# Sums of squares behind the two output projections: one product with ones for the first token block instead of eight

## The chip, the cores and the metric

The kernel runs on all 8 cores of one Trainium2 chip, one program per core, with no traffic between the cores. Two cores carry a sample of the denoising step (1024 latent tokens each), the other six carry context prompts (up to four prompts of 256 tokens each). The metric is device time in microseconds (us) of the slowest core, and smaller is better. Each core has five engines with instruction queues of their own: TensorE (PE in the profile, with its weight loads as PEld), VectorE (DVE), ScalarE (ACT), GpSimd (POOL) and SyncE (SP). They meet only through semaphores.

## The reference, cut to what matters

Two layers; each adds three residual branches to x (1024 tokens by 1024 channels on a core), and each branch begins with an RMS norm over the channels.

```python
def rms_norm(x, g):
    xf = x.astype(jnp.float32)
    y = xf * lax.rsqrt(jnp.mean(xf * xf, axis=-1, keepdims=True) + EPS)
    return (y * g.astype(jnp.float32)).astype(x.dtype)

hh = modulate(rms_norm(x, g[0]), mod[:, 0], mod[:, 1])
x = x + 0.5 * mod[:, 2][:, None, :] * swiglu(hh, ffn1_gate, ffn1_up, ffn1_down)
hh = modulate(rms_norm(x, g[1]), mod[:, 3], mod[:, 4])
y = mix_ab(hh, ...)       # even layer: attention and RG-LRU, then @ w_out_ab
y = fourier_mix(hh, ...)  # odd layer: 2-D DFT, then @ w_out_c
x = x + mod[:, 5][:, None, :] * y
hh = modulate(rms_norm(x, g[2]), mod[:, 6], mod[:, 7])
x = x + 0.5 * mod[:, 8][:, None, :] * swiglu(hh, ffn2_gate, ffn2_up, ffn2_down)
```

The change is in the mean of squares of the third norm of each layer, which reads the x that the output projection (`@ w_out_ab`, `@ w_out_c`) has just updated.

## The kernel before

**Tiling.** Channels lie on the 128 partitions, tokens on the free axis. `X[:, t, c, :]` holds 128 channels (chunk c of 8) of 512 tokens (token block t of 2) in f32; `H[:, c, ...]` is the normed and modulated input of a branch in bf16. Every large product is a series of 128x128 weights against 512 tokens, summed in a PSUM bank.

**Program.** The order is written out by hand for each engine: setup, `ffn(0)`, `mixer0`, `ffn(1)`, `ffn(2)`, `mixer1`, `ffn(3)`. Nothing is scheduled at run time; an engine waits at the head of its queue for a semaphore to reach a count. `mixer0` and `mixer1` end in `out_proj(0)` and `out_proj(1)`.

**A norm.** There are 12 of them, numbered b = 2 times the norm plus t; b = 4 and 5 lie behind the first output projection, b = 10 and 11 behind the second. The steps of a norm are:

- ScalarE squares a chunk of X (`square`, line 821 in the profile, as all activations).
- TensorE multiplies by a matrix of ones (`ONESB`), which sums over the 128 partitions and puts the sum on all of them. In the plain form (`ss`, line 411) it does so for each of the 8 chunks and adds them up in PSUM bank 6 or 7. The squares lie in `SQ`, bf16, with a place for each chunk.
- In the second form, for the b in the list `ADDED`, squares go to two f32 buffers `SQF` in turn, VectorE adds them up (`added`, line 1058, 7 additions over 8 chunks, the last one rounded to bf16 in `SQS`), and TensorE does one product with ones (`ss_added`, line 419). `SQF`, `SQA` and `SQS` lie in the memory of `SQ`.
- ScalarE makes the reciprocal root from the bank (`rsqrt`: a logarithm, then an exponential), VectorE multiplies X by it (`normed`, line 1058), and ScalarE scales and shifts into H (`hmod`, line 821).

**The output projection.** `out_block(l, t, d)` (line 484) is 8 products for output chunk d. VectorE adds the gated result to X (`stt` in its `out_proj`, line 1061, counted in `s_ox`). In the first token block of layer 0 the results rotate over four banks, everywhere else over two, so a block waits for the X update of the block two before it. Then ScalarE squares the chunk. In the first token block TensorE's `out_proj` follows block d with the product with ones of chunk d-2; the last two come behind blocks 0 and 1 of the second token block. Behind each block d > 1 of the second token block comes the product of chunk d-2 of norm nb+1.

ScalarE's `out_proj` makes the 8 squares of the first token block, two of the second, then `rsqrt(nb)`, then for d = 2 to 7 some `hmod` and the next square. VectorE's has the X updates, with `normed` of the first token block behind the updates d = 2 to 7 of the second. After this `ffn` starts on token block 0 with line 381, whose first eight products wait one by one for a chunk of H.

**Weights.** GpSimd's queue loads 1 MB slabs into a ring of four places (`RING`, line 1517) and the down matrices into `WD` (line 1527). A load waits until the slab that held the place has been used: for the output weights, until blocks 3 and 7 of the second token block are done.

The lines that the change and the prediction touch:

Of the kernel before, what the change touches and what calls it, by code (L numbers as in the profile page):

```python
# [169 lines left out]
def build():  # L170
# [134 lines left out]
    def gate_of(l, sub, c):  # L305
        return COEF[:, l, sub, 1, c:c + 1]
# [42 lines left out]
    DSU_RDY = 12  # L349
    NORM = {(l, sub): (l * 3 + sub) * 2 for l in range(2) for sub in range(3)}  # L350

    ADDED = (2, 3, 6, 7, 8, 9)
    SS_END = list(np.cumsum([0] + [1 if b in ADDED else 8 for b in range(12)]).tolist())

    def given_up(use):
# [15 lines left out]
    def pe_program(e):  # L371
# [32 lines left out]
        def ss(b, c):  # L404

            if c == 0 and b >= 2:
                q.wait_ge(s_rs, 2 * (b - 2) + 1)
            if c == 0 and b % 2 == 1:
                q.wait_ge(s_adad, ADA_BEFORE[b])
            q.wait_ge(s_sq, 8 * b + c + 1)  # L410
            e.matmul(PS[6 + b % 2], ONESB[:], SQ[:, c, :], start=c == 0, stop=c == 7).then_inc(s_ss, 1)

        def ss_added(b):

            q.wait_ge(s_rs, 2 * (b - 2) + 1)
            if b % 2 == 1:
                q.wait_ge(s_adad, ADA_BEFORE[b])
            q.wait_ge(s_sqa, 7 * ADDED.index(b) + 7)
            e.matmul(PS[6 + b % 2], ONESB[:], SQS, start=True, stop=True).then_inc(s_ss, 1)
# [46 lines left out]
        def out_block(l, t, d):  # L466

            o = l * 16 + t * 8 + d
            filled(("out", l, d // 4))
            if l == 1 and d == 0:  # L470
                q.wait_ge(s_fcd, 8 + 8 * (t + 1))
                q.wait_ge(s_fmid, 4 * (t + 1))
                q.wait_ge(s_xup, 48)
            if l == 0 and d == 0:
                q.wait_ge(s_aob, 14 + 2 * t)
                q.wait_ge(s_yb, 4)
            if l == 0 and t == 0:
                if d >= 4:
                    q.wait_ge(s_ox, d - 3)
            else:  # L480
                q.wait_ge(s_ox, o - 1)
            w = slab(("out", l, d // 4))
            for k in range(8):
                ins = e.matmul(PS[OUT_PS[o]], w[:, k, (d % 4) * 128:(d % 4) * 128 + 128], mixed_rows(l, k, t),  # L484
                               start=k == 0, stop=k == 7)
            ins.then_inc(s_om, 1)

        def out_proj(l):
            nb = NORM[l, 2]
            for t in range(2):  # L490
                for d in range(8):
                    if l == 1 or t == 1 or d > 0:
                        out_block(l, t, d)
                    if d > 1:
                        ss(nb + t, d - 2)
                    elif t == 1:
                        ss(nb, 6 + d)

        def xb(j, t, k0=0, k1=8):
            use = ("in", "S0" if j < 2 else "S1")  # L500
# [174 lines left out]
        def mixer0():  # L675
# [61 lines left out]
            qk_ss(5)  # L737
            attention(J_END[1], J_END[3])
            out_proj(0)

        def channel(n):
# [26 lines left out]
        def mixer1():  # L768
            b1 = NORM[1, 1] + 1
            q.wait_ge(s_h, 8 * b1)  # L770
            q.wait_ge(s_cs, 16)
            for n in range(8):
                channel(n)
                if n == 1:
                    ss_added(b1)
            q.wait_ge(s_rs, 2 * b1 + 1)
            for ls in ADA_FOU:
                ada(*ls)
            q.wait_ge(s_h, 8 * (b1 + 1))
            for n in range(8, 16):  # L780
                channel(n)
            q.wait_ge(s_ft, 32)
            q.wait_ge(s_fcd, 8)
            q.wait_ge(s_fca, 8)
            q.wait_ge(s_adad, ADA_N[ADA_FOU[-1]] + 1)
            for tb in range(2):
                middle(tb)
                for g in range(4):
                    position(tb, g)
            out_proj(1)  # L790
# [21 lines left out]
    def act_program(e):  # L812
        q = Eng(e)

        def act(out, in_, func, bias=None, scale=None):
            kw = {}
            if bias is not None:
                kw["bias"] = bias
            if scale is not None:
                kw["scale"] = scale  # L820
            return e.activation(out=out, in_=in_, func=func, **kw)  # L821

        def square(b, c, sem_x, value):
            q.wait_ge(sem_x, value)
            if b in ADDED:
                q.wait_ge(s_ss, SS_END[b] if b % 2 == 0 else SS_END[b - 1])
                q.wait_ge(s_sqa, 7 * ADDED.index(b) + (0 if c < 2 else max(1, c - 2)))
                act(SQF[c % 2], X[:, b % 2, c, :], AF.Square).then_inc(s_sq, 1)
                return
            if b > 0:  # L830
                q.wait_ge(s_ss, SS_END[b] if b - 1 in ADDED else SS_END[b - 1] + c + 1)
            act(SQ[:, c, :], X[:, b % 2, c, :], AF.Square).then_inc(s_sq, 1)
# [221 lines left out]
    def dve_program(e):  # L1054
        q = Eng(e)

        def tt_(out, in0, in1, op):
            return e.tensor_tensor(out=out, in0=in0, in1=in1, op=op)  # L1058

        def stt(out, in0, scalar, in1, op0, op1):  # L1060
            return e.scalar_tensor_tensor(out=out, in0=in0, scalar=scalar, in1=in1, op0=op0, op1=op1)  # L1061
# [69 lines left out]
        def normed(b, c0, c1_):  # L1131
            q.wait_ge(s_rs, 2 * b + 2)
            for c in range(c0, c1_):
                q.wait_ge(s_h, 8 * b + c - 2)
                tt_(TMP[(8 * b + c) % 3], X[:, b % 2, c, :], RS[b % 2], ALU.mult).then_inc(s_tm, 1)

        def added(b, c):
            n = 7 * ADDED.index(b) + c - 1
            q.wait_ge(s_sq, 8 * b + c + 1)
            q.wait_ge(s_sqa, n)  # L1140
            if c == 7:
                q.wait_ge(s_ss, SS_END[b])
            tt_(SQS if c == 7 else SQA, SQF[0] if c == 1 else SQA, SQF[c % 2], ALU.add).then_inc(s_sqa, 1)
# [57 lines left out]
        def out_proj(l):  # L1201
            nb = NORM[l, 2]
            q.wait_ge(s_coef, COEF_N[l, 1, "gate"])
            for t in range(2):
                for d in range(8):
                    q.wait_ge(s_om, l * 16 + t * 8 + d + 1)
                    stt(X[:, t, d, :], PS[OUT_PS[l * 16 + t * 8 + d]], gate_of(l, 1, d), X[:, t, d, :], ALU.mult, ALU.add).then_inc(s_ox, 1)
                    if l == 0 and t == 1 and d == 2:
                        for i in range(2):
                            q.wait_ge(s_nk[i], 64)  # L1210
                    if t == 1 and d >= 2:
                        normed(nb, *((0, 1), (1, 2), (2, 3), (3, 5), (5, 7), (7, 8))[d - 2])
# [146 lines left out]
        def mixer0():  # L1359
# [97 lines left out]
            divided(14)  # L1457
            divided(15)
            out_proj(0)

        def mixer1():
            b1 = NORM[1, 1] + 1
            q.wait_ge(s_dn, 48)
            for i in range(4):
                channel(2 * i)
                normed(b1, 2 * i, 2 * i + 2)
            for ls in ADA_FOU:
                ada(*ls)
            for n in range(8, 16, 2):
                channel(n)  # L1470
            q.wait_ge(s_fm, 16)
            for tb in range(2):
                for g in range(4):
                    q.wait_ge(s_odd, 4 * tb + g + 1)
                    even, odd = PP[g % 2][:, 0:512], ODD[g % 2]
                    tt_(H[:, g, tk(tb)], even, odd, ALU.add).then_inc(s_fcd, 1)
                    tt_(H[:, 4 + g, tk(tb)], even, odd, ALU.subtract).then_inc(s_fcd, 1)
            out_proj(1)
# [252 lines left out]
def _get_prog():  # L1731
    if not _PROG:
        _PROG[0] = build()
    return _PROG[0]
# [118 lines left out]
```

## Time and profile before

| | |
|---|---|
| time, median of 2 runs | 1309.37 us (1307.54 to 1311.2) |
| the profiled execution's own time | 1309.12 us |
| its span on the slowest core (core 1) | 1307.6 us |
| spans of the other cores | 1298.0 to 1303.8 us |
| PE busy | 1206.9 us, 92% |
| DVE busy | 557.5 us, 43% |
| ACT busy | 418.2 us, 32% |
| granted TensorE clock, mean of core 1 | 0.970 |
| output projection of layer 0 | 489.8 to 521.9 us |
| output projection of layer 1 | 1043.7 to 1074.5 us |

The span is the time from the first to the last instruction of a core. A matmul's shown duration (379 ns for 512 tokens) overlaps that of the next one; how often they follow each other is read from the chain of waits. The granted clock is the share of full speed that TensorE was given: 1.00 in both output projections of core 1.

### The profile page before, as it was taken

To read this page: it belongs to the slowest core of one execution; us is meant where nothing else is said; L and a number is where in the kernel's file an instruction comes from. 1 tells how busy PE (TensorE), PEld (TensorE's weight loads), DVE (VectorE), ACT (ScalarE), POOL (GpSimd) and SP (SyncE) were. 2 spreads that over 40 slices of the span, in tenths; PEclk is the share of its full clock that TensorE was granted. 3 is DMA by queue.
4 is the path that set the end of the run, shared out by engine and by line. 5 is a ranking of instruction groups with operands and counts; after the bars stand their busy time and mean duration, and the time that the engine had idled before them with its cause. 6 is when DMAs were issued, how large, how long until landed. Compare 5 with 4: busy or idle time off the path is not lost.

```text
span 1307.6 us, 17481 instructions; the slowest of 8 cores (1298.0 to 1307.6 us)
## 1 busy us (share of the span) xinstructions
PE 1206.9 (92%) x6414; PEld 560.8 (43%) x6414; DVE 557.5 (43%) x840; ACT 418.2 (32%) x598; POOL 118.6 (9%) x170
## 2 busy tenths in 40 slices
PE   1599999998797689999899999999997999999999
PEld 0244444444343344444344444444444444444444
DVE  1233412345985665355536434445634353422111
ACT  3351111237775865411111341111134254111100
POOL 1001000012352010001100000100000000010000
PEclk9799999999898889999999999999997999999999
DMA  9969977515524277589991059998316335993011
GB/s 184 202 109 160 169 120 112 79 14 96 108 50 87 59 124 146 90 142 151 172 157 29 1 99 156 156 169 146 68 29 171 57 67 90 156 151 67 17 57 57
DMA packets 27938, 139.75 MB, mean 107 GB/s; under 512 B 5072, under 2 KB 5328, under 8 KB 15952
## 3 DMA queue, kind: packets, MB, share of 16 engines
q0 software_dynamic: 22096, 121.12, 56.0%
q1 hardware_dynamic: 5760, 17.52, 3.8%
q8 instruction: 53, 0.87, 0.3%
q14 instruction: 29, 0.24, 0.1%
HBM read 251.33 MB, written 8.40 MB: 199 GB/s over the span
## 4 chain that ended last, share of the span: by engine, by line
PE 81%; DMA 7%; ACT 4%; DVE 3%; issue 3%; POOL 0%; DVEq 0%; ACTq 0%; POOLq 0%
PE pp L381 44%; PE pp L455 23%; DMA RING<-wgu 5%; PE pp L484 4%; DMA RING<-wada 2%; PE pp L758 2%; ACT SCR L821 2%; PE pp L645 1%; PE pp L622 1%; PE pp L554 1%; PE pp L533 1%; PE pp L508 1%; ACT H L821 1%; PE pp L391 1%; PE pp L628 1%
## 5 line engine op out<-in xcount | busy, mean ns | idle before, releaser
L381 PE MATMUL pp<-H,RING 128*128 128x512 bf16 x2880 | 633.6, 382 | 16.2 <-DMA RING<-wgu 10.2
L381 PEld LDWEIGHTS pp<-H,RING 128*128 128x128 bf16 x2880 | 281.9, 98 | 358.9 <-issue 29.3
L821 ACT ACTIVATE SCR<-pp 128x512 f32<-128x512 f32 (+1 forms) x226 | 150.6, 668 | 515.3 <-PE pp L381 468.4
L455 PE MATMUL pp<-HID,WD 128*128 128x512 bf16 x1408 | 306.3, 379 | 0.0
L1058 DVE TENSOR_TENSOR HID<-SCR,pp 128x512 bf16<-128x512 f32 x176 | 121.0, 688 | 360.1 <-PE pp L381 355.1
L455 PEld LDWEIGHTS pp<-HID,WD 128*128 128x128 bf16 x1408 | 137.2, 98 | 164.2
L1061 DVE SCALAR_TENSOR_TENSOR X<-pp,COEF,X 128x512 f32<-128x512 f32 x96 | 71.9, 751 | 215.6 <-PE pp L455 191.5
L821 ACT ACTIVATE SCR<-X 128x512 bf16<-128x512 f32 (+1 forms) x96 | 58.8, 625 | 221.8 <-DVE X L1061 187.2
L1061 DVE SCALAR_TENSOR_TENSOR SCR<-RING,SCF,SCR 128x512 f32<-128x512 bf16 x133 | 99.6, 749 | 8.7 <-DVE SCR L1061 0.5
L821 ACT ACTIVATE H<-SCR,MOD,COEF 128x512 bf16<-128x512 f32 x96 | 71.7, 805 | 20.9 <-DVE MOD L1058 14.4
L1058 DVE TENSOR_TENSOR SCR<-X,SCR 128x512 f32<-128x512 f32 x96 | 62.2, 685 | 20.9 <-ACT SCR L821 19.3
L1517 POOL DMA_DIRECT2D RING<-wgu x44 | 23.5, 534 | 389.4 <-PE pp L381 253.5
L391 PE MATMUL pp<-SC,RING 128*128 128x1 bf16 x544 | 16.4, 164 | 36.4 <-DMA RING<-wada 32.9
L1517 POOL DMA_DIRECT2D RING<-wada x36 | 20.0, 556 | 311.1 <-PE pp L381 228.4
L622 PE MATMUL pp<-RING,SB 128*128 128x256 bf16 (+1 forms) x160 | 25.1, 290 | 23.5 <-DVE HID L1343 12.2
L1058 DVE TENSOR_TENSOR SCR<-SCR 128x512 f32<-128x512 f32 (+1 forms) x61 | 41.9, 686 | 4.8 <-ACT SCR L821 2.5
L484 PE MATMUL pp<-H,RING 128*128 128x512 bf16 x160 | 39.4, 379 | 0.0
L645 PE MATMUL pp<-SCR,HID 128*128 128x256 bf16 (+1 forms) x224 | 34.1, 282 | 0.3 <-DVE HID L1058 0.3
L1527 POOL DMA_DIRECT2D WD<-wdn x44 | 23.5, 539 | 114.8 <-PE pp L455 76.1
L391 PEld LDWEIGHTS pp<-SC,RING 128*128 128x128 bf16 x544 | 16.1, 99 | 39.3 <-issue 37.7
L821 ACT ACT_TABLE_LOAD x22 | 28.2, 1283 | 13.9 <-DMA PAR<-par 3.9
L554 PE MATMUL pp<-H,RING 128*128 128x512 bf16 x128 | 32.2, 390 | 0.1
(108 smaller groups left out, 648.8 us busy)
## 6 DMA issues: line engine op xcount, KB each, us to landing
RING<-wgu POOLq DMA_DIRECT2D x44, 1024.0 KB, 14.2
RING<-wada POOLq DMA_DIRECT2D x36, 1024.0 KB, 10.6
WD<-wdn POOLq DMA_DIRECT2D x44, 512.0 KB, 16.8
RING<-win POOLq DMA_DIRECT2D x5, 1024.0 KB, 9.8
X<-xin SPq DMA_DIRECT2D x2, 2048.0 KB, 17.4
RING<-wout POOLq DMA_DIRECT2D x4, 1024.0 KB, 10.2
yout<-X SPq DMA_DIRECT2D x16, 256.0 KB, 2.1
RING<-btab POOLq DMA_DIRECT2D x4, 896.0 KB, 9.3
```

The costliest lines, as they stand in the source:

```text
L381: ins = e.matmul(out, wv[:, k, cols], H[:, k, tk(t)], start=k == 0, stop=k == 7)
L391: ins = e.matmul(PS[ADA_PS.get((l, s), 7)][:, cc:cc + 1], w[:, k, cc * 128:(cc + 1) * 128], SC[:, k:k + 1], start=k == 0, stop=k == 7)
L455: ins = e.matmul(PS[4 + g % 2], WD[:, f, d * 128:(d + 1) * 128], HID[:, f, tk(t)], start=f == 0, stop=f == NF - 1)
L484: ins = e.matmul(PS[OUT_PS[o]], w[:, k, (d % 4) * 128:(d % 4) * 128 + 128], mixed_rows(l, k, t), start=k == 0, stop=k == 7)
L554: ins = e.matmul(PS[QK_PP[u] * 2 + half], w[:, k, c0:c0 + 128], H[:, k, tk(t)], start=k == 0, stop=k == 7)
L622: e.matmul(S[:, h, a, cols], SB2[:, own, :], tb[:, h, var, e0 + cols.start:e0 + cols.stop], start=a == 0 and i == 0, stop=False)
L645: ins = e.matmul(PS[4 + ci % 2][:, h * 256 + cols.start:h * 256 + cols.stop], Vz[:, jt, j, h * 64:h * 64 + 128], EB[n % 3][:, h, a, cols], ...
L758: ins = e.matmul(PP[i % 2][:, tk(part)], AB[:, tt, g, part * 128:(part + 1) * 128], tab[:, tt, tk(tb)], start=tt == 0, stop=tt == 7)
L821: return e.activation(out=out, in_=in_, func=func, **kw)
L1058: return e.tensor_tensor(out=out, in0=in0, in1=in1, op=op)
L1061: return e.scalar_tensor_tensor(out=out, in0=in0, scalar=scalar, in1=in1, op0=op0, op1=op1)
L1517: e.dma_start(out=dst, in_=src).then_inc(s_ring[s], 16)
```

## The change

Norms b = 4 and b = 10, the first token block behind each output projection, join the list `ADDED`. TensorE then has no product with ones in the first token block, and one behind block 1 of the second. VectorE gets 7 additions per projection: `added(nb, d-1)` behind the X update of d = 2 to 7, and `added(nb, 7)` directly after the last of these. ScalarE's squares of the first token block go to the two `SQF` buffers in f32, each waiting for the addition that frees its buffer. As the second token block's squares go to `SQ`, which overlaps these buffers, the first of them now waits for the one product with ones (`square` waits for `SS_END[b]` where b-1 is in `ADDED`). The second token block keeps its eight products.

```diff
-    ADDED = (2, 3, 6, 7, 8, 9)
+    ADDED = (2, 3, 4, 6, 7, 8, 9, 10)
@@ pe_program, out_proj
                     if l == 1 or t == 1 or d > 0:
                         out_block(l, t, d)
-                    if d > 1:
+                    if t == 1 and d > 1:
                         ss(nb + t, d - 2)
-                    elif t == 1:
-                        ss(nb, 6 + d)
+                    elif t == 1 and d == 1:
+                        ss_added(nb)
@@ dve_program, out_proj
                     stt(X[:, t, d, :], PS[OUT_PS[l * 16 + t * 8 + d]], gate_of(l, 1, d), X[:, t, d, :], ALU.mult, ALU.add).then_inc(s_ox, 1)
+                    if t == 0 and d > 1:
+                        added(nb, d - 1)
+                    if t == 0 and d == 7:
+                        added(nb, 7)
                     if l == 0 and t == 1 and d == 2:
```

What `square`, `added` and `ss_added` do is unchanged:

```python
def square(b, c, sem_x, value):
    q.wait_ge(sem_x, value)
    if b in ADDED:
        q.wait_ge(s_ss, SS_END[b] if b % 2 == 0 else SS_END[b - 1])
        q.wait_ge(s_sqa, 7 * ADDED.index(b) + (0 if c < 2 else max(1, c - 2)))
        act(SQF[c % 2], X[:, b % 2, c, :], AF.Square).then_inc(s_sq, 1)
        return
    if b > 0:
        q.wait_ge(s_ss, SS_END[b] if b - 1 in ADDED else SS_END[b - 1] + c + 1)
    act(SQ[:, c, :], X[:, b % 2, c, :], AF.Square).then_inc(s_sq, 1)
```

On TensorE's queue in layer 1, from block 7 of the first token block to block 2 of the second, before (pp is PSUM, SCR holds the squares, line 484 is a block of the projection; nm_sq counts squares, x_mix counts X updates):

```order
L484 MATMUL pp<-H,RING 128x512 [waits x_mix]
L484 MATMUL pp<-H,RING 128x512 x7
L411 MATMUL pp<-SCR,ONESB 128x512 [waits nm_sq]
L484 MATMUL pp<-H,RING 128x512 [waits dft_dve,dft_mid,x_mix]
L484 MATMUL pp<-H,RING 128x512 x7
L411 MATMUL pp<-SCR,ONESB 128x512 [waits nm_sq]
L484 MATMUL pp<-H,RING 128x512 [waits x_mix]
L484 MATMUL pp<-H,RING 128x512 x7
L411 MATMUL pp<-SCR,ONESB 128x512 [waits nm_sq]
L484 MATMUL pp<-H,RING 128x512 [waits x_mix]
L484 MATMUL pp<-H,RING 128x512 x7
L411 MATMUL pp<-SCR,ONESB 128x512 [waits nm_sq]
```

The same place of the changed kernel (nm_add counts additions of squares):

```order
L484 MATMUL pp<-H,RING 128x512 [waits x_mix]
L484 MATMUL pp<-H,RING 128x512 x7
L484 MATMUL pp<-H,RING 128x512 [waits dft_dve,dft_mid,x_mix]
L484 MATMUL pp<-H,RING 128x512 x7
L484 MATMUL pp<-H,RING 128x512 [waits x_mix]
L484 MATMUL pp<-H,RING 128x512 x7
L419 MATMUL pp<-SCR,ONESB 128x512 [waits nm_add]
L484 MATMUL pp<-H,RING 128x512 [waits x_mix]
L484 MATMUL pp<-H,RING 128x512 x7
L411 MATMUL pp<-SCR,ONESB 128x512 [waits nm_sq]
```

Three products with ones between these blocks (chunks 5, 6 and 7) have become one, behind block 1 of the second token block; the first product of norm nb+1 keeps its place behind block 2.

On VectorE's queue in layer 1, around the end of the first token block, the changed kernel has these rows, where before there were eleven X updates (line 1061) in a row ahead of the first `normed`:

```order
L1061 SCALAR_TENSOR_TENSOR X<-pp,COEF,X 128x512 [waits out_mm]
L1058 TENSOR_TENSOR SCR<-SCR 128x512 [waits nm_sq,nm_add]
L1061 SCALAR_TENSOR_TENSOR X<-pp,COEF,X 128x512 [waits out_mm]
L1058 TENSOR_TENSOR SCR<-SCR 128x512 [waits nm_sq,nm_add]
L1058 TENSOR_TENSOR SCR<-SCR 128x512 [waits nm_sq,nm_add,nm_ss]
L1061 SCALAR_TENSOR_TENSOR X<-pp,COEF,X 128x512 [waits out_mm] x3
L1058 TENSOR_TENSOR SCR<-X,SCR 128x512 [waits nm_rs,nm_h]
```

Additions have come between the X updates; the two last stand together, ahead of the three updates of the second token block. ScalarE's instructions keep their order.

## Rows read from the trace of the kernel before

**Rows 1.** The page: span, then busy time, share of it, instructions of an engine.
```profile
span 1307.6 us, 17481 instructions; the slowest of 8 cores (1298.0 to 1307.6 us)
PE 1206.9 (92%) x6414; PEld 560.8 (43%) x6414; DVE 557.5 (43%) x840; ACT 418.2 (32%) x598; POOL 118.6 (9%) x170
```
**Rows 2.** Waits of PE from 480 us on: total us, times, longest.
```profile
PE pp L381 <- DMA RING<-wgu: 5.1, 2, 4.2
...
PE pp L381 <- ACT H L821: 1.3, 2, 0.7
...
PE pp L411 <- ACT SCR L821: 0.6, 1, 0.6
```
**Rows 3.** Chain that ended last, layer 1, first token block: start us, us, what.
```profile
1051.01 0.22 PE pp L411
1051.23 1.73 PE pp L484 x8
```
**Rows 4.** Timeline, layer 0's first blocks, FFN's first products: start us, us, instruction, [idle before, releaser].
```profile
494.69 2.07 DVE L1061 SCALAR_TENSOR_TENSOR X<-pp,COEF,X 128x512 f32<-128x512 f32 x3
...
495.13 0.59 PE L484 MATMUL pp<-H,RING 128*128 128x512 bf16 x2
495.54 1.95 ACT L821 ACTIVATE SCR<-X 128x512 bf16<-128x512 f32 x3 [1.84 <-DVE X L1061]
...
496.31 0.38 PE L411 MATMUL pp<-SCR,ONESB 128*128 128x512 bf16 x1 [0.59 <-ACT SCR L821]
...
521.91 1.67 PE L381 MATMUL pp<-H,RING 128*128 128x512 bf16 x7
```
**Rows 5.** Timeline, layer 1, second token block: block 1 to the first normed.
```profile
1060.78 1.89 PE L484 MATMUL pp<-H,RING 128*128 128x512 bf16 x8
...
1062.50 0.38 PE L411 MATMUL pp<-SCR,ONESB 128*128 128x512 bf16 x1
...
1062.77 0.75 DVE L1061 SCALAR_TENSOR_TENSOR X<-pp,COEF,X 128x512 f32<-128x512 f32 x1 [1.19 <-PE pp L484]
1063.67 0.63 ACT L821 ACTIVATE SCR<-X 128x512 bf16<-128x512 f32 x1 [1.31 <-DVE X L1061]
...
1064.33 0.69 ACT L821 ACTIVATE SCR<-pp,SM 128x512 f32<-128x512 f32 x1
...
1065.91 0.69 DVE L1058 TENSOR_TENSOR SCR<-X,SCR 128x512 f32<-128x512 f32 x1 [0.44 <-ACT SCR L821]
```
**Rows 6.** Timeline of DVE, added squares behind the third FFN (norm b = 9).
```profile
990.36 0.75 DVE L1061 SCALAR_TENSOR_TENSOR X<-pp,COEF,X 128x512 f32<-128x512 f32 x1 [3.40 <-PE pp L455]
991.02 0.68 DVE L1058 TENSOR_TENSOR SCR<-SCR 128x512 f32<-128x512 f32 x1
992.12 0.69 DVE L1058 TENSOR_TENSOR SCR<-SCR 128x512 bf16<-128x512 f32 x1 [0.42 <-ACT SCR L821]
992.73 0.69 DVE L1482 CAST HID<-pp 128x516 bf16<-128x516 f32 x1
```
**Rows 7.** Chain that ended last, the same place.
```profile
991.25 0.64 ACT SCR L821
...
992.96 0.39 PE pp L419
...
993.44 0.70 ACT SCR L821
```
**Rows 8.** Timeline of layer 1, the last product of the first gate group.
```profile
1076.83 0.38 PE L381 MATMUL pp<-H,RING 128*128 128x512 bf16 x1 [0.65 <-ACT H L821]
```
**Rows 9.** Stretches: us, busy us (instructions) by engine, clock, DMA share, GB/s.
```profile
510.00:514.00 4.00, 4.00 (x20) 1.77 (x19) 2.19 (x3) 1.95 (x4) 0.00 (x0) 1.00 0.07 13
```
```profile
600.00:610.00 10.00, 10.00 (x48) 4.54 (x47) 6.25 (x11) 1.79 (x3) 1.54 (x3) 1.00 1.01 156
```
**Rows 10.** Chain that ended last, the longest wait behind layer 0's projection.
```profile
635.05 18.48 DMA RING<-wgu
```
**Rows 11.** DMA of the second output slab (issued 483.25): count, KB, us to landing.
```profile
RING<-wout POOLq DMA_DIRECT2D x1, 1024.0 KB, 11.7
```

## The prediction, made before the changed kernel ran

> **What bounds the kernel now.** The page comes first: TensorE is busy for 1206.9 of 1307.6 us on the slowest core, VectorE for 557.5 and ScalarE for 418.2 [rows 1]. A busy share says little about one stage, so TensorE's waits come next, from the first output projection to the end. Of them, only one lies inside a projection: 0.6 us, for the first square in layer 0 [rows 2]. Everywhere else in both projections TensorE follows its own queue. The chain of waits agrees: in the first token block of layer 1 it alternates between 1.73 us for a block of 8 products and 0.22 us for one product with ones [rows 3]. A product of 512 columns thus costs 0.216 us (1.73 / 8), whichever line it has, and its shown 0.38 us is mostly overlap. So the products with ones are on the path that sets the end, and the first question is whether anything late takes their place. The second is whether the later stages start earlier by as much.
>
> **What is removed.** Eight products with ones become one in each layer: 14 fewer, at 0.216 us each, 3.02 us. The Trainium skill ("TensorE: Matmul & The Clock Gate", Back-to-back issue gap) gives about 131 ns per product for a sustained stream of 512 columns; by that figure the 14 would be worth an estimated 1.83 us and not 3.02. The chain shows 0.216 us per product here at a granted clock of 1.00, so the row is taken.
>
> In layer 0 a wait goes too. Block 2's last two products start at 495.13 [rows 4], so a product behind them could start at 495.13 + 2 x 0.216 = 495.56. The product with ones of chunk 0 starts at 496.31, because the square is only made from 495.54 on. That is 0.75 us (the row's 0.59 counts from the modelled end). In the changed kernel block 3 stands in this place. It has a bank of its own in the rotation over four and waits for no square. Block 4, 1.73 us later at 497.29, waits for the first X update, which starts at 494.69 [rows 4] and is long done, and for the second weight slab, issued at 483.25 and landed 11.7 us later, at 494.95 [rows 11]. So the 0.75 us is gained in full. In layer 1 there is no such wait.
>
> Sum: 3.02 + 0.75 = 3.77 us, 2.26 in layer 0 and 1.51 in layer 1.
>
> **What is added, and what hides it.** VectorE gets 14 additions. The same addition is in the trace: 0.68 us from f32 to f32, 0.69 to bf16, and it starts 0.66 us after the start of the X update ahead of it [rows 6]; the next instruction follows 0.61 us after its start. An update with an addition thus takes 1.27 us of VectorE's queue per block (1.44 if nothing overlapped), and TensorE brings a block every 1.73 us. The additions are costed at nothing for that reason; at 1.73 us per pair the cover is gone. The squares cost ScalarE 0.63 us into bf16 [rows 5] and 0.64 us into f32 [rows 7]: nothing. An addition of chunk d-1 stands behind update d. Chunk d-1's square starts 0.90 us after its update [rows 5] and ends at 1.53, while update d only starts at 1.73, so VectorE does not wait for it. In layer 0 the first updates come bunched, three within 2.07 us [rows 4], and the first addition waits for the second square, until about 496.9; update 3, due about 497.6, then starts nearly on time, and block 5 needs only update 1.
>
> The tight place is the end of the first token block. Count from the start of block 7. Blocks of the second token block start at 1.73 and 3.45, the one product with ones is due at 5.18, and block 2 at 5.40. Update 7 starts at 1.99 (a block's start to its update, 1060.78 to 1062.77 [rows 5]), its square at 2.89. The addition of chunk 7 starts 0.87 us after the square's start (991.25 to 992.12), at 3.76, and the product with ones can follow 0.84 us behind (992.12 to 992.96), at 4.60 [rows 6, 7]. It is due at 5.18, so TensorE does not wait: 0.6 us to spare.
>
> Two things queue behind. On VectorE the update of block 0 of the second token block, due at 3.72, starts at 4.37, and ends at 5.12. Block 2 waits for this one, at 5.40. That leaves 0.1 to 0.3 us, the least slack of all. On ScalarE the next square now waits for the product with ones: 0.48 us behind its start (992.96 to 993.44 [rows 7]), at 5.66. The square after that is bound by its own update (5.44 + 0.90 = 6.34), and the logarithm follows 0.66 us later (1063.67 to 1064.33 [rows 5]), at 7.00. That is 1.60 us behind the start of block 2. Before, block 2 started at 1062.72 (0.22 behind the product at 1062.50) and the logarithm at 1064.33, 1.61 behind [rows 5]. From here to the FFN everything stands to TensorE's blocks as before. The FFN's first wait, 0.65 us for the last chunk of H [rows 8], stays and moves along.
>
> **Later stages.** The gain of layer 0 must pass through the second FFN, where TensorE waits for a weight slab: its longest wait, 4.2 us [rows 2], behind a load that was issued at 635.05 and took 18.48 us [rows 10]. There the DMA engines are busy all the time [rows 9]. But every load there is issued when TensorE gives up a ring place, and between the projection's loads and the FFN's stands a stretch of 4 us with a DMA share of 0.07 [rows 9]. The backlog is thus made anew from loads that are all issued earlier by the same amount, and the whole pattern should move as one. The slabs that the FFN needs first have landed by then, at 510, while the FFN started at 521.91 [rows 4] and now starts about 519.6. So I count on the whole 3.77 us.
>
> **Rivals.**
>
> *The weights do not move along.* If the slab that TensorE waits for landed at the same time as before, the 2.26 us of layer 0 would only lengthen that wait, and layer 1 alone would give 1.51 us: 1307.9. For it: the full DMA share. Against it: the pause at 510 us. Chance 0.14.
>
> *The norm, not TensorE, ends the stage.* If logarithm, `normed` and `hmod` were bound to something that does not move, the FFN would start as before and nothing would change: 1309.4. For it: ScalarE is busy without a break ahead of the last chunk of H, and the FFN waits for it. Against it: the logarithm keeps its 1.6 us from block 2, and what follows is fed by blocks. Chance 0.07.
>
> *VectorE's queue becomes the bound.* This is the one on the other side. If each addition had to wait for the square just made, a block would take 0.90 + 0.87 + 0.61 = 2.38 us instead of 1.73 in the first token block, 0.65 more for 7 blocks in both layers, 9.1 us: 1314.7, slower than before. It decides from 2.0 us per block on (1.73 + 3.77 / 14). For it: squares and additions share two buffers and wait for each other. Against it: the addition stands one update behind its square, so the pair takes 1.27. Chance 0.04.
>
> **How the numbers follow.** The profiled execution took 1309.12 us, 0.25 below the median of the runs, 1309.37. The sum gives 1305.35 against its own time and 1305.6 against the median, and 1305.6 is the forecast, with a chance of 0.72. The two runs before already differ by 3.7 us, about the size of the effect, so around any case the measured median may lie 2 us or so to either side. The likeliest case alone spans 1303.3 to 1307.9. The range takes in the rival with 1307.9 and the one with 1309.4, not the slow one, and leaves on the lower side room for the scatter of a median: 1302.0 to 1309.5. The remaining 0.03 is for what no row here speaks of. Within 2% (26 us, about what a measurement of this kernel can tell from no change) lie all the cases named: 0.98; 0.01 for either side.
>
> **What the profile after would show.** TensorE: 16 products fewer on line 411 and 2 more on line 419; first token blocks with 1.73 us from block to block; the wait of line 411 for ScalarE in layer 0 gone; no wait of line 419 there. The FFN behind layer 0 starts 2.3 us earlier against the start of the projection, the one behind layer 1 1.5 us. VectorE: update and addition within 1.3 to 1.4 us, the logarithm 1.6 us behind block 2. The wait of 4.2 us for a slab is as long as before. The prediction is wrong if line 419 or the blocks behind it wait, if the time from the projection's start to the FFN's start shrinks by less than 3.4 us in both layers together, or if the slab's wait grows by about 2 us.

## The result, and the profile after

| | before | changed |
|---|---|---|
| median | 1311.4 us (32 runs) | 1306.77 us (33 runs) |
| ratio | | 0.9977, 95% interval 0.9969 to 0.9985 |
| profiled execution | 1309.12 us | 1307.21 us |
| span of the slowest core | 1307.6 us | 1305.7 us (core 2) |

The changed kernel is 3.0 us faster (0.0023 of 1311.4), with an interval of 2.0 to 4.1 us. That is within 2%, as forecast. The worked sum of 3.77 us lies inside the interval, and the median inside the range. Eleven of the runs before and three of the changed kernel took 1345 to 1521 us; the ratio leaves them out, so it shows less than the 4.6 us between the two medians, which take in all runs.

The page of the changed kernel has the span and the busy times, answering to [rows 1]. TensorE has 14 products fewer and VectorE 14 instructions more, which cost it 9 us of busy time that nobody waits for.

```profile
span 1305.7 us, 17489 instructions; the slowest of 8 cores (1296.7 to 1305.7 us)
...
PE 1206.3 (92%) x6400; PEld 559.9 (43%) x6400; DVE 566.5 (43%) x854; ACT 418.2 (32%) x598; POOL 118.7 (9%) x170
```

TensorE's waits from 480 us on (core 2; total us, times, longest), answering to [rows 2]:

```profile
PE pp L381 <- DMA RING<-wgu: 4.5, 2, 4.1
PE pp L419 <- DVE SCR L1058: 1.8, 1, 1.8
...
PE pp L381 <- ACT H L821: 1.3, 2, 0.7
PE pp L391 <- issue: 1.0, 1, 1.0
```

The wait for the first square in layer 0 has gone. The wait for a weight slab is as long as before, 4.1 us. The one wait of line 419 belongs to norm b = 9 behind the third FFN, and the kernel before has it too, 1.8 us long. The last row is new: line 391 is a group of modulation products, and "issue" says that nothing in the profile released them. It is looked at below.

Layer 0's projection, timeline of the changed kernel, core 2. First the place where block 3 follows block 2, answering to [rows 4]:

```profile
496.76 0.59 PE L484 MATMUL pp<-H,RING 128*128 128x512 bf16 x2
497.19 1.46 PE L484 MATMUL pp<-HID,RING 128*128 128x512 bf16 x6
```

Then the end of the first token block, from block 7 of it to block 2 of the second:

```profile
504.10 1.46 PE L484 MATMUL pp<-HID,RING 128*128 128x512 bf16 x6
...
506.10 0.75 DVE L1061 SCALAR_TENSOR_TENSOR X<-pp,COEF,X 128x512 f32<-128x512 f32 x1 [0.38 <-PE pp L484]
506.76 0.68 DVE L1058 TENSOR_TENSOR SCR<-SCR 128x512 f32<-128x512 f32 x1
...
507.00 0.63 ACT L821 ACTIVATE SCR<-X 128x512 f32<-128x512 f32 x1 [1.09 <-DVE X L1061]
...
507.87 0.69 DVE L1058 TENSOR_TENSOR SCR<-SCR 128x512 bf16<-128x512 f32 x1 [0.42 <-ACT SCR L821]
508.48 0.74 DVE L1061 SCALAR_TENSOR_TENSOR X<-pp,COEF,X 128x512 f32<-128x512 f32 x1
...
509.28 0.38 PE L419 MATMUL pp<-SCR,ONESB 128*128 128x512 bf16 x1
...
509.50 1.46 PE L484 MATMUL pp<-HID,RING 128*128 128x512 bf16 x6
...
509.76 1.27 ACT L821 ACTIVATE SCR<-X 128x512 bf16<-128x512 f32 x2 [2.13 <-PE pp L419]
...
510.93 0.67 ACT L821 ACTIVATE SCR<-pp,SM 128x512 f32<-128x512 f32 x1
```

Block 3 starts at 496.76 + 2 x 0.216, without a pause. Counted from block 7's start (504.10), the last addition starts at 3.77 (worked out: 3.76), the next X update at 4.38 (4.37), the product with ones at 5.18 (5.18), block 2 at 5.40 (5.40), the square behind the product at 5.66 (5.66) and the logarithm at 6.83 (7.00). TensorE has no idle time in front of line 419 here, and on all eight cores no wait inside either projection.

So where is the time? The same four stretches of every core, from first product to first product, mean of the eight cores of one profiled execution, in us:

```
stretch                                             before   changed
first projection to second FFN (L484 to L381)        32.05     29.83
second FFN, up to its down products (L381 to L455)  161.16    161.88
second mixer, first product to middle (L748 to L765) 22.31     23.88
second projection to fourth FFN (L484 to L381)       30.80     29.27
```

The two projections gave 2.22 and 1.53 us, as worked out (2.26 and 1.51). The second mixer, which the diff does not touch, became 1.57 us longer. The second FFN's 0.7 us more has to be told from scatter: single cores lie between 159.4 and 163.9 us in these two executions.

In the second mixer stand three groups of 32 one-column products (line 391). The timeline of TensorE, changed kernel, core 2, then core 6, and then the kernel before, core 1:

```profile
1002.42 0.86 PE L391 MATMUL pp<-SC,RING 128*128 128x1 bf16 x27 [0.42 <-DVE MOD L1058]
1004.33 0.29 PE L391 MATMUL pp<-SC,RING 128*128 128x1 bf16 x5 [1.05 <-issue]
```
```profile
1000.36 0.86 PE L391 MATMUL pp<-SC,RING 128*128 128x1 bf16 x27 [0.42 <-DVE MOD L1058]
1003.35 0.29 PE L391 MATMUL pp<-SC,RING 128*128 128x1 bf16 x5 [2.13 <-issue]
```
```profile
1003.67 0.99 PE L391 MATMUL pp<-SC,RING 128*128 128x1 bf16 x32 [0.42 <-DVE MOD L1058]
```

Before, the third group runs through. In the changed kernel TensorE stops in the middle of it, behind product 27, with no semaphore between. It does so on all eight cores, behind the same product, for 0.5 to 2.1 us.

### The profile page after: what moved, and what is told of

It is laid out like the page before. It is cut to its first block, busy times and chain, and to the rows that moved or that the text cites. A ratio compares the mean times of both kernels' runs of the same rounds, so it can differ in the third digit from the quotient of the medians.

```text
span 1305.7 us, 17489 instructions; the slowest of 8 cores (1296.7 to 1305.7 us)
## 1 busy us (share of the span) xinstructions
PE 1206.3 (92%) x6400; PEld 559.9 (43%) x6400; DVE 566.5 (43%) x854; ACT 418.2 (32%) x598; POOL 118.7 (9%) x170
## 4 chain that ended last, share of the span: by engine, by line
PE 82%; DMA 7%; ACT 4%; DVE 3%; issue 3%; POOL 0%; DVEq 0%; ACTq 0%; POOLq 0%
PE pp L381 44%; PE pp L455 23%; DMA RING<-wgu 5%; PE pp L484 4%; DMA RING<-wada 2%; PE pp L758 2%; ACT SCR L821 2%; PE pp L645 1%; PE pp L622 1%; PE pp L554 1%; PE pp L533 1%; PE pp L508 1%; PE pp L391 1%; PE pp L628 1%; ACT HID L821 1%
## 5 line engine op out<-in xcount | busy, mean ns | idle before, releaser
L821 ACT ACTIVATE SCR<-X 128x512 f32<-128x512 f32 (+1 forms) x96 | 58.8, 625 | 213.6 <-DVE X L1061 176.4
L1058 DVE TENSOR_TENSOR SCR<-SCR 128x512 f32<-128x512 f32 (+1 forms) x75 | 51.4, 686 | 6.1 <-ACT SCR L821 3.8
```

## The experiments

**Theory one.** TensorE's instructions are themselves fetched by DMA, in blocks of 16 KB; the page counts 53 such packets on queue q8 (0.87 MB) in both kernels. The change takes 21 instructions out ahead of the second mixer in layer 0: 7 products, 7 weight loads and 7 waits, half of the difference in the number of TensorE's events in the trace, 13689 and 13647 (core 1). These events over the 53 packets make about 256 instructions for each. If a block boundary falls unluckily, the short products of line 391, 0.03 us each with a weight load apiece, use the stream up faster than it arrives. **The rival:** the stall comes from the additions or from the earlier arrival at the mixer, or is chance. The first four kernels tell this apart, and also a **third theory**: that the second FFN, waiting for its weights, takes part of layer 0's gain.

**a0_after**: the changed kernel again, beside the next three on one chip.

> The changed kernel itself, unchanged, on the chip of the three kernels beside it. Theory one (the shorter instruction stream): in its trace TensorE stands still for 0.5 to 2.1 us on every core at product 27 of 32 of the third modulation group in the second mixer (line 391), and for nothing that a semaphore releases; before, no core did. Both projections are shorter by 2.25 and 1.5 us. So the kernel is 3.77 less about 1.4 us faster than before, 2.0 to 3.0 us, ratio 0.998. Theory two (the stall is chance): the stall is missing in this execution on some cores, and the ratio is 0.997.

Measured: 0.9985 (0.9977 to 0.9994). That is 2.0 us, with an interval of 0.8 to 3.0 us that the worked 3.77 lies outside of. The projections take 29.80 and 29.28 us. The stall is on 5 of 8 cores (0.2 to 1.3 us), always behind product 27; the second mixer's stretch is 22.85 us. So the place is fixed, but not the size. Neither theory is met in full: the stall was expected on every core by the first, and chance would not choose the same product each time.

**e1_layer0**: only the first projection's norm. In this and the next, `out_proj` on both engines takes the form of the norm from the list.

```diff
-    ADDED = (2, 3, 4, 6, 7, 8, 9, 10)
+    ADDED = (2, 3, 4, 6, 7, 8, 9)
```

> Only norm b = 4 is added on VectorE; layer 1 keeps its eight products. Both theories: the first projection takes 29.85 us instead of 32.1, the second 30.8 as before. Theory one (what matters is how many TensorE instructions stand ahead of the second mixer): layer 0 alone takes the 21 instructions out, so the stall of 0.5 to 2.1 us at line 391 is there on all cores, and the kernel gains only 0.3 to 1.7 us. The rival (the stall comes with the additions of layer 1 or is chance): no stall, gain 2.26 us. A third theory, that part of layer 0's gain goes into the longer wait for a weight slab in the second FFN: the stretch from the FFN's start to its down products is 161.9 us and not 161.2 in the mean of the cores.

Measured: 0.9989 (0.9980 to 0.9997), 1.4 us. Projections 29.81 and 30.81 us. The stall is on 5 of 8 cores (0.2 to 1.5 us) and not on all, and the mixer's stretch is 22.97 us. Core 2, timeline of TensorE:

```profile
1003.94 0.86 PE L391 MATMUL pp<-SC,RING 128*128 128x1 bf16 x27 [0.41 <-DVE MOD L1060]
1006.31 0.29 PE L391 MATMUL pp<-SC,RING 128*128 128x1 bf16 x5 [1.51 <-issue]
```

Layer 0's change alone brings the stall, at the same product. The ratio's interval reaches from 0.4 to 2.6 us and tells neither theory from the other; the trace does.

**e2_layer1**: only the second projection's norm.

```diff
-    ADDED = (2, 3, 4, 6, 7, 8, 9, 10)
+    ADDED = (2, 3, 6, 7, 8, 9, 10)
```

> Only norm b = 10 is added on VectorE; layer 0 keeps its eight products. First projection 32.1 us as before, second 29.3 instead of 30.8. Theory one: nothing is taken out ahead of the second mixer, so there is no stall at line 391 there and the gain is the full 1.5 us. The rival (the stall comes with layer 1's change): the stall is there and the gain is about 0. The second FFN's stretch up to its down products is 161.2 us in the mean, as before, under the theory that layer 0's gain lengthens the slab's wait.

Measured: 0.9990 (0.9981 to 0.9999), 1.3 us. Projections 32.05 and 29.29 us, no stall on any core, mixer's stretch 22.26 us. The second FFN's stretch is 162.06 us (161.2 was expected by the third theory), against 162.16 in a0_after and 161.99 in e1_layer0 on the same chip, and TensorE's waits for weights in it are 5.3, 5.4 and 5.3 us in the mean of the cores. With layer 0's gain and without, it is as long. Single cores scatter from 160.4 to 164.0 us, so 2.26 us kept back there would show; the 0.7 us of the third theory is not seen, but so small a part cannot be excluded.

**e3_pad10**: the changed kernel with its stream filled up again.

```diff
+        q.wait_ge(s_dsu, DSU_RDY)
+        for _ in range(10):
+            e.matmul(PS[5][:, 0:1], ONESB[:], ONESB[:, 0:1], start=True, stop=True)
         q.wait_ge(s_asu, 4)
         ada(*ADA_PRO[0])
```

> The changed kernel with 10 products of one column ahead of its first group of products, while TensorE waits for the first weights (until about 31 us), so that the instruction stream is as long ahead of the second mixer as before (10 weight loads and 10 products for the 21 instructions taken out). They cost no time there. Theory one: the stall at line 391 is gone on all cores and the whole 3.8 us are gained, ratio 0.997, about 1.4 us faster than the changed kernel. The rival (the stall comes from the earlier arrival at the second mixer, or from the change there): the stall stays as long and the time is that of the changed kernel.

Measured: 0.9970 (0.9958 to 0.9982), 3.9 us. No stall on any core, mixer's stretch 22.19 us, projections 29.81 and 29.30. Timeline of TensorE on core 1, the third group:

```profile
1005.23 0.99 PE L391 MATMUL pp<-SC,RING 128*128 128x1 bf16 x32 [0.42 <-DVE MOD L1061]
```

Instructions 980 us earlier, which compute nothing that is used, take the stall away. The arrival at the mixer is that of the changed kernel, so the rival falls. Whether the whole kernel gains cannot be said from this pair alone, as the two intervals overlap.

**e4_before_pad118**: the kernel before, with `range(118)` in the same place.

> The kernel before, norms as they were, with 118 products of one column (236 instructions with their weight loads) at the start, where TensorE waits for its first weights until about 19 us. Theory one (what matters is where the second mixer's modulation groups lie in the instruction stream, which is fetched in blocks of 16 KB, 256 instructions): 236 more is 20 fewer up to a whole block, so the stall at line 391 appears without any of the change, on several cores at 0.5 to 2.1 us; the stretch from the second mixer's first product to the middle product of the DFT takes 22.8 to 23.9 us in the mean instead of 22.3, and the kernel is 0.3 to 1.5 us slower than before. The rival (the stall belongs to the additions or to the shorter projection): no stall, 22.3 us, the time of before.

Measured: ratio 1.000 (0.9986 to 1.0015). The stall appears, on 3 of 8 cores, 0.2 to 1.1 us, in a kernel with the old norms and projections of 32.05 and 30.81 us. Core 0, timeline of TensorE:

```profile
1000.85 0.83 PE L391 MATMUL pp<-SC,RING 128*128 128x1 bf16 x26 [0.41 <-DVE MOD L1061]
1002.73 0.30 PE L391 MATMUL pp<-SC,RING 128*128 128x1 bf16 x6 [1.05 <-issue]
```

It stands behind product 26 and not 27: with 236 instructions more, the stream is 20 short of a whole block more, with 21 fewer it was 21 short. The place in the stream decides. The mixer's stretch is 22.57 us, only 0.3 more than before and less than expected, and the whole kernel shows no loss; but its interval, 2 us to either side, would hide the 0.3 to 1.5 us that was expected.

**e5_pad74**: the changed kernel with `range(74)`.

> The changed kernel with 74 products of one column at the start: its stream ahead of the second mixer is then 127 instructions, half a block, longer than before. Theory one: the groups of line 391 lie elsewhere in a block, and the stall goes or moves to another place; the ratio is 0.997 if it falls where TensorE waits or is slow, as with 10 of them. The rival (only the count of before helps): stall as in the changed kernel, ratio 0.9985.

Measured: 0.9977 (0.9966 to 0.9989), no stall at line 391, mixer's stretch 22.22 us. The count of before is not the only one that helps.

**e6_adds_at_once**: tests the rival on the slow side.

```diff
-                    if t == 0 and d > 1:
-                        added(nb, d - 1)
-                    if t == 0 and d == 7:
-                        added(nb, 7)
+                    if t == 0 and d > 0:
+                        added(nb, d)
```

> The changed kernel with each addition directly behind the update of its own chunk, so that VectorE waits for the square just made. The recorded prediction prices this at 2.38 us per block instead of 1.73, 0.65 more for 7 blocks: each projection 4.5 us longer (29.85 to about 34.3 us in layer 0, 29.3 to 33.8 in layer 1), the kernel about 5 us slower than before, ratio 1.004. If VectorE's queue were far from being the bound even so (TensorE runs ahead over the banks, four of them in layer 0), the projections would stay within 1 us of 29.8 and 29.3.

Measured: 1.0042 (1.0030 to 1.0055), 5.5 us slower than before. The projections take 34.98 and 32.85 us. Timeline of layer 1 on core 1:

```profile
1057.73 0.74 DVE L1061 SCALAR_TENSOR_TENSOR X<-pp,COEF,X 128x512 f32<-128x512 f32 x1
1058.62 0.63 ACT L821 ACTIVATE SCR<-X 128x512 f32<-128x512 f32 x1 [1.67 <-DVE X L1061]
1059.42 0.69 DVE L1058 TENSOR_TENSOR SCR<-SCR 128x512 f32<-128x512 f32 x1 [0.95 <-ACT SCR L821]
1060.03 0.75 DVE L1061 SCALAR_TENSOR_TENSOR X<-pp,COEF,X 128x512 f32<-128x512 f32 x1
...
1060.92 1.89 PE L484 MATMUL pp<-H,RING 128*128 128x512 bf16 x8 [0.38 <-DVE X L1061]
```

Update to update now takes 2.30 us (worked out: 2.38), TensorE waits for it, and both projections together are 8.7 us longer than in the changed kernel (9.1). Layer 1 lost less than layer 0 (3.6 us against 5.2). The mechanism of this rival is real. The order of the code, one update between a square and its addition, keeps it away. The run also bears on the weights: the second FFN starts 5.2 us later against the start of the projection than in the changed kernel, and its stretch of 162.63 us is no shorter than there (161.88 to 162.23). Weights that land at a fixed time would have taken up to the whole slab wait, 4 to 5 us, off it.

**e7_product_early**: tests the tight place.

```diff
-                    elif t == 1 and d == 1:
+                    elif t == 1 and d == 0:
                         ss_added(nb)
```

> The changed kernel with the one product with ones a block earlier, behind block 0 of the second token block instead of block 1. It is then due 3.45 us behind the start of block 7, and by the working of the prediction the last addition lets it go at 4.60: TensorE waits 1.15 us in each projection, and in the trace line 419 has two new waits for VectorE of about 1.1 us. Part comes back only if the logarithm, now earlier, shortens what follows, which it should not. Each projection is 1.0 to 1.2 us longer than in the changed kernel, the kernel 2.2 us slower than it, about the time of before. If the additions end earlier than worked out, the wait is shorter by as much.

Measured: 1.0000 (0.9991 to 1.0009), 3.0 us slower than the changed kernel's first ratio (2.2 was expected). The projections take 31.05 and 30.43 us, 1.2 more each. Waits of TensorE from 480 us on, and the timeline of layer 0, on core 0:

```profile
PE pp L419 <- DVE SCR L1058: 3.8, 3, 1.8
```
```profile
506.10 0.60 PE L484 MATMUL pp<-H,RING 128*128 128x512 bf16 x2
507.69 0.38 PE L419 MATMUL pp<-SCR,ONESB 128*128 128x512 bf16 x1 [0.99 <-DVE SCR L1058]
```

Of the 3.8 us in three waits, 1.8 were there before; two new ones of 1.0 us have come. The product could have started at 506.10 + 0.43 = 506.53 and started at 507.69, 1.16 us late; 1.15 was expected.

**a1_after, e8_pad10, e9_pad5, e10_pad20**: the changed kernel and three stream lengths, `range(10)`, `range(5)` and `range(20)`, on one chip.

> The changed kernel once more, beside three stream lengths on one chip. By the first measurements its ratio is 0.9977 and 0.9985; expected 0.998, with the stall at line 391 on some or all cores and the 16 KB instruction fetch that precedes it at 992 to 1005 us, not at 980 us.

> The kernel with 10 products at the start a second time. Theory one: ratio 0.997, about 1.0 to 1.5 us faster than the changed kernel in the same measurement, instruction fetch at about 980 us, no stall. If the gain of the first measurement was scatter: the ratio of the changed kernel.

> Half of the stream given back: 5 products, 10 instructions, so 11 fewer than before ahead of the second mixer. If the fetch at 980 us hangs on a sharp edge in the stream that lies within the 21 instructions, this kernel is wholly like the changed one (stall, 0.998) or wholly like the one with 10 (none, 0.997); if the loss grows with the number of missing instructions, about half of the stall is left.

> 20 products, 40 instructions, 19 more than before ahead of the second mixer. Theory one: the fetch stays at about 980 us or earlier, no stall at line 391, ratio 0.997. The rival that only the count of before helps: stall again, 0.998.

```
kernel       ratio to before (interval)     cores with stall   mixer's stretch, us
a1_after     0.9979 (0.9969 to 0.9989)      4 of 8             22.76
e9_pad5      0.9972 (0.9961 to 0.9982)      0                  22.35
e8_pad10     0.9982 (0.9971 to 0.9992)      0                  22.21
e10_pad20    0.9977 (0.9966 to 0.9987)      0                  22.33
```

The stall obeys: 5 products (10 instructions with their weight loads) take it away wholly, so it hangs on an edge that lies within them. The time does not. e8_pad10 is the kernel of e3_pad10, and its ratio of 0.9982 is not better than that of the changed kernel beside it. What the filling saves in the mixer on this chip, 0.4 to 0.6 us in the mean, is below what these measurements can tell. Over all measurements the changed kernel gained 3.0, 2.0 and 2.8 us, and the five filled ones 3.9, 3.0, 2.4, 3.7 and 3.0 us: 2.6 and 3.2 us in the mean, with the intervals of single ones 1 us or more to either side. No version is shown to beat the changed kernel.

**The fetch itself.** The DMA view of a stretch lists the queue: kind, packets, MB, share. The kernel before, core 2, from 980 to 983 us; the changed kernel, core 2, from 1001 to 1004; e3_pad10, core 1, from 985 to 988:

```profile
q8 instruction: 1, 0.02, 1.8%
```
```profile
q8 instruction: 1, 0.02, 2.0%
```
```profile
q8 instruction: 1, 0.02, 2.4%
```

The changed kernel has no such packet from 975 to 1001 us, while its short products begin at 999.45. Over all profiled executions the distance between packets tells the two kinds apart. On the 56 cores of the seven executions without a stall (before, e2, e3, e5, e8, e9, e10), at most 34.4 us pass from one packet to the next between 930 us and the end of the third group. On the 56 cores of the other seven (the changed kernel three times, e1, e4, e6, e7) there is a distance of 39.5 to 45.2 us, and the packet at its end comes at 991.9 us or later; 38 of these cores stand still for 0.2 us or more. That these are TensorE's packets fits their count: 54 in e4 and e5, whose streams are 236 and 148 instructions longer, and 53 in all others.

The times also tie the stall to this packet. On these 38 cores the product that ends the stall starts 2.2 to 3.0 us after the packet's start (in the changed kernel 1004.33 after 1001.83 on core 2, 1003.35 after 1001.05 on core 6), however long the stall is. On the other 18 cores the same product is held up for less than 0.2 us or not at all, and on none of them does it start sooner than 2.2 us after the packet. So the stall is as long as the packet is late.

## Why the prediction was right, and where it missed

**Price of a product, and what is removed: right.** Blocks follow at 1.73 us, and the projections lost 2.22 and 1.53 us, where 2.26 and 1.51 were worked out. The 131 ns per product of the Trainium skill ("TensorE: Matmul & The Clock Gate", Back-to-back issue gap) would have made it an estimated 1.67 us in layer 0 (7 x 0.131 + 0.75) and 0.92 in layer 1; the stretches decide for the row's 0.216 us.

**The wait in layer 0: right.** Block 3 starts without a pause, 0.75 us earlier than it would have behind the wait.

**Additions and squares at nothing: right.** The update and its addition take 1.27 us of VectorE's queue (506.10 to 506.76 and 507.87 to 508.48), and no wait for it appears in the projections. e6_adds_at_once shows what the cover is worth: 8.7 us of projection, and a kernel slower than before.

**The tight place: right to 0.02 us,** but for the logarithm, which came 0.17 us earlier than worked out. e7_product_early put the end of the last addition to the test: with the product due one block earlier, TensorE waits 1.16 us for it, where 1.15 was worked out.

**Weights move along: right.** The first comparison alone would have left it open (161.9 against 161.2 us in the second FFN). e2_layer1 beside a0_after and e1_layer0 shows it (162.06, 162.16 and 161.99), and e6_adds_at_once, where the FFN starts 5.2 us later and is no shorter. The rival with 1307.9 falls by this, not by the whole kernel's time, which is too near. A few tenths of a microsecond could still be lost there.

**The step that missed: "So I count on the whole 3.77 us."** The measured time is inside the range, but the sum had no term for TensorE's own instruction supply. In the second mixer a stall of up to 2.1 us appeared where nothing is waited for. In the mean of the cores the mixer was 1.57 us longer in the first profiled execution, and 0.4 to 0.7 us in the two later ones (22.85 and 22.76 us against 22.19 to 22.35 with a filled stream). With it, 3.77 becomes an estimated 2.2 to 3.4 us, and 3.0, 2.0 and 2.8 were measured. That the stall is the whole of the shortfall is not shown: 3.77 lies in the first and third interval and outside the second, and the filled kernels, which have no stall, gained 3.2 us in the mean. That 1306.77 was measured so near the forecast 1305.6 is in part luck, as the stall's size changes from one execution to the next. The experiments show that the stall hangs on the number of TensorE instructions ahead of it (e1 against e2, e3, e9, and e4, which has it without the change). The list of what would show the steps right or wrong had no place for it either; only the comparison of stretches that the diff does not touch brought it up.

**Left open.** Why the packet arrives at about 980 us in some streams and at 992 us or later in others is not shown, nor why it is late enough for a stall on all cores in one execution of the changed kernel and on four in another. That the late packet ends the stall is inferred from the times of 56 cores; no run moved the packet alone.

## What to carry to other kernels

Where the busiest engine follows its own queue without gaps, an instruction moved off it is worth its spacing in the chain (0.216 us here), not its shown duration (0.38), as long as each new wait has been placed on a clock counted from one common event, as was done here to 0.02 us. Then compare the stages that the change does not touch too: a gain of a few microseconds can be met by a loss elsewhere that depends only on how many instructions stand ahead. Ratios with intervals of 0.1% cannot settle half a microsecond, while the stretches of eight cores in one trace can show it where they agree among themselves (22.1 to 22.6 us in the mixer before, but 159.4 to 162.3 in the second FFN).

## What was not expected of the hardware

TensorE's instruction stream arrives in 16 KB packets, 53 of them in this kernel. In seven executions, where 39.5 to 45.2 us passed between two of them ahead of the third group, TensorE stood still on 38 of 56 cores for 0.2 to 2.4 us, in the middle of a row of 32 products of one column (0.03 us each) and behind the same product in kernels with the same stream. It went on 2.2 to 3.0 us after the start of the late packet. Ten instructions more, some 980 us earlier, or 21 fewer, some 490 us earlier, decided on it.
